# Pooling operands in unused activation tiles, memory statistics two halves later, expert gathers written out

**Profiler page.** The page is one execution under the profiler, slowest core; times in us unless marked ns, Lnnn a source line. Parts: engine busy times, 40 slices in busy tenths (PEclk is TensorE's granted clock), DMA queues, the critical chain, the costliest instruction groups (busy, mean ns, idle before and its releaser), DMA issues.

```text
span 2245.6 us, 29610 instructions
## 1 busy us (share of the span) xinstructions
PE 1880.3 (84%) x11380; PEld 1528.1 (68%) x11380; DVE 1330.6 (59%) x2041; ACT 746.0 (33%) x1174; POOL 927.4 (41%) x1042
## 2 busy tenths in 40 slices
PE   7989877999899988778999797792877677877776
PEld 7989877999899978668999776692333233333332
DVE  6765765665487455557664574359868734534544
ACT  5443332544344334434443354431202112011111
POOL 5512620001552365230005012006677777777773
PEclk9999988999999989889999897796988898998988
DMA  7775633455566555333556343218899999999995
GB/s 239 225 262 170 204 104 112 153 185 206 169 218 196 195 169 157 125 103 127 177 193 202 102 132 124 78 59 313 329 398 386 378 405 401 394 402 401 399 398 208
DMA packets 248219, 516.37 MB, mean 230 GB/s; under 512 B 16017, under 2 KB 157634, under 8 KB 248130
## 3 DMA queue, kind: packets, MB, share of 16 engines
q0 software_dynamic: 83280, 302.06, 35.4%
q1 hardware_dynamic: 164178, 211.92, 28.4%
q10 hardware_dynamic: 672, 1.18, 0.2%
HBM read 509.86 MB, written 5.26 MB: 229 GB/s over the span
## 4 chain that ended last, share of the span: by engine, by line
PE 31%; POOL 28%; issue 21%; DVE 13%; ACT 4%; DMA 3%; POOLq 0%; ACTq 0%; SPq 0%; DVEq 0%
POOL GU L559 10%; POOL GV L559 9%; PE PX L598 5%; PE PX L599 5%; PE PX L600 5%; PE P L598 3%; DVE WL L1386 3%; PE P L599 3%; PE P L600 3%; POOL adaW L480 3%; ACT WH L1022 2%; DMA adaW<-in_w_ada 2%; POOL adaW L482 2%; DVE GU L1951 2%; POOL adaW L484 1%
## 5 line engine op out<-in xcount | busy, mean ns | idle before, releaser
L989 PE MATMUL P<-GV,M 128*128 128x512 f32 x1024 | 509.6, 661 | 149.9 <-ACT M L1342 147.4
L598 PE MATMUL PX<-hTh,WH 128*128 128x256 f32 x2024 | 587.8, 290 | 39.3 <-DVE WL L1386 11.6
L599 PE MATMUL PX<-hTl,WH 128*128 128x256 f32 x2024 | 580.3, 287 | 0.0
L600 PE MATMUL PX<-hTh,WL 128*128 128x256 f32 x2024 | 579.9, 287 | 0.0
L989 PEld LDWEIGHTS P<-GV,M 128*128 128x128 f32 x1024 | 215.5, 214 | 443.1 <-issue 357.7
L1386 DVE TENSOR_TENSOR WL<-WR,WH 128x2048 fp32r<-128x2048 f32 x134 | 320.6, 2392 | 301.6 <-ACT WH L1022 301.5
L1951 DVE CUSTOM_DVE_ANT_0 GU<-GU,PX 128x1024 f32<-128x1024 f32 x256 | 294.8, 1217 | 263.7 <-DMA GU<-in_peer_u,lam 239.4
L598 PEld LDWEIGHTS PX<-hTh,WH 128*128 128x128 f32 x2024 | 396.6, 196 | 47.2 <-issue 27.9
L599 PEld LDWEIGHTS PX<-hTl,WH 128*128 128x128 f32 x2024 | 396.5, 196 | 0.5
L600 PEld LDWEIGHTS PX<-hTh,WL 128*128 128x128 f32 x2024 | 395.9, 196 | 0.0
L1022 ACT ACTIVATE WH<-WR 128x2048 fp32r<-128x2048 f32 x134 | 255.8, 1910 | 391.1 <-PE P L600 201.0
(11 more groups left out here) (282 smaller groups left out, 2117.9 us busy)
## 6 DMA issues: line engine op xcount, KB each, us to landing
WR<-in_ffn_w_up SPq DMA_DIRECT2D x88, 1024.0 KB, 7.5
WR<-in_ffn_w_down SPq DMA_DIRECT2D x44, 1024.0 KB, 6.5
adaW<-in_w_ada POOLq DMA_DIRECT2D x48, 512.0 KB, 4.9
WR<-in_diff_w_in SPq DMA_DIRECT2D x14, 1024.0 KB, 6.5
WR<-in_w_in SPq DMA_DIRECT2D x13, 1024.0 KB, 6.8
WR<-in_mem_w_kv SPq DMA_DIRECT2D x8, 1024.0 KB, 7.7
WR<-in_peer_wq SPq DMA_DIRECT2D x8, 1024.0 KB, 7.8
WR<-in_pool_w_in SPq DMA_DIRECT2D x6, 1024.0 KB, 6.4
```

The costliest lines, as they stand in the source:

```text
L598: mm(o, wh, xh, start=first, stop=False, skip_group_check=skip)
L599: mm(o, wh, xl, start=False, stop=False, skip_group_check=skip)
L600: return mm(o, wl, xh, start=False, stop=last, skip_group_check=skip)
L989: last = mm(P[2 * t + q][:], diag[:, g, i], GV[:, g, i, q * 512:q * 512 + 512], start=False, stop=False, skip_group_check=True)
```

**Starting point.**

| what | before |
|---|---|
| median of 3 runs (lowest to highest) | 2242.32 us (2238.54 to 2247.46) |
| profiled execution, its span | 2246.81 us, 2245.6 us |
| busy TensorE / VectorE / ScalarE / GpSimd, of the span | 84% / 59% / 33% / 41% |
| indirect gathers, GU and GV | 256 + 256, mean 963 and 967 ns of GpSimd |
| GpSimd's queue (software_dynamic) | 302.06 MB, 35.4% of 16 DMA engines' span |
| chain of waits: GpSimd, at the gathers' line | 28%, of it 10% (GU) and 9% (GV) |

**Computes.**

```python
def first_block(...):
    mem_n = rmsnorm(mem, mem_norm_g)
    for i in range(DEPTH):                       # DEPTH = 2: pooling, then differential attention
        kv = mem_n @ mem_w_kv[i]
        x = x + 0.5 * swiglu(rmsnorm(x, norm_g[i, 0]), ffn_w_up[i, 0], ffn_w_down[i, 0])
        h = rmsnorm(x, norm_g[i, 1])
        mix = pool_layer(h, ...)                 # or diff_layer; both begin with proj = h @ w_in
        x = x + mix
        x = x + 0.5 * swiglu(rmsnorm(x, norm_g[i, 2]), ffn_w_up[i, 1], ffn_w_down[i, 1])
    return rmsnorm(x, final_norm_g)

def peer_ffn(h, w_query, sub_keys, u_emb, v_emb):
    ...
    e_idx = jnp.take_along_axis(cand_idx, pos, axis=-1)
    g = jax.nn.softmax(g_s, axis=-1)
    u = u_emb[e_idx]
    act = jax.nn.gelu(jnp.einsum('btd,bthkd->bthk', hc, u), approximate=False)
    return jnp.einsum('bthk,bthkd->btd', g * act, v_emb[e_idx])
```

**Modification.** The pooling layer's two operand parts go to tiles 12 to 19 of actH and actL instead of hTh and hTl, and are made right after the first down projection, together with the squares for its norm. The memory's statistics and what follows from them move by two halves of the down projection. The gathers read the index tile directly, without a copy, and GpSimd's loop of 15 rounds becomes straight code.

```diff
+    CALL_OF = [c for c, (_, hs) in enumerate(ALL_CALLS) for _ in range(16 * len(hs) // NG)]
...
+    def operands(name):
+        if name == "pool_in":
+            return actH[:, 12:12 + KT], actL[:, 12:12 + KT]
+        return hTh, hTl
...
-        def gathers(buf, idx, table, landed, par):
+        def gathers(buf, table, landed, n):
             for i in range(NG):
-                pool.indirect_dma_start(buf[:, par, i, :], None, table,
-                                        bass.IndirectOffsetOnAxis(ap=idx[:, par, i:i + 1], axis=0)).then_inc(landed[par], 16)
+                at = n * NG + i
+                pool.indirect_dma_start(buf[:, n % 2, i, :], None, table,
+                                        bass.IndirectOffsetOnAxis(ap=eidx[:, at:at + 1], axis=0)).then_inc(landed[n % 2], 16)
...
-        with pool.Fori(0, GROUPS - 1) as r:
-
-            for g in range(2):
-                pool.wait_ge(S["dots_ready"], r * 2 + (g + 1))
-                nc.gpsimd.tensor_tensor(small[:, 50 + g:51 + g], small[:, 58:59], small[:, 58:59], ALU.add)
-                nc.gpsimd.tensor_copy(idxu[:, g, :], eidx[:, bass.ds(r * 2 * NG + ((2 + g) * NG), NG)]).then_inc(S["iu_ready"], 1)
-                pool.wait_ge(S["iu_ready"], r * 2 + (g + 3))
-                nc.gpsimd.tensor_tensor(small[:, 52 + g:53 + g], small[:, 58:59], small[:, 58:59], ALU.add)
-                gathers(GU, idxu, ub, u_landed, g)
-                pool.wait_ge(S["v_used"], r * 2 + (g + 1))
-                nc.gpsimd.tensor_tensor(small[:, 54 + g:55 + g], small[:, 58:59], small[:, 58:59], ALU.add)
-                nc.gpsimd.tensor_copy(idxv[:, g, :], eidx[:, bass.ds(r * 2 * NG + ((2 + g) * NG), NG)]).then_inc(S["iv_ready"], 1)
-                pool.wait_ge(S["iv_ready"], r * 2 + (g + 3))
-                nc.gpsimd.tensor_tensor(small[:, 56 + g:57 + g], small[:, 58:59], small[:, 58:59], ALU.add)
-                gathers(GV, idxv, vb, v_landed, g)
+        for n in range(2, 2 * GROUPS):
+            pool.wait_ge(S["index_ready"], CALL_OF[n] + 1)
+            pool.wait_ge(S["dots_ready"], n - 1)
+            gathers(GU, ub, u_landed, n)
+            pool.wait_ge(S["v_used"], n - 1)
+            gathers(GV, vb, v_landed, n)
...
         def mem_statistics(v):
-            if v == 2:
+            if v == 4:
                 pe.wait_ge(S["std_ready"], 1)
                 pe.wait_ge(S["sqs_ready"], NORMS["mem"][2] + 1)
                 mm(P[6][:, 0:T], ones[:], NT[:, 0], start=True, stop=True).then_inc(S["ss_ready"], 1)
...
@@ ScalarE, late_norm
-            if name == "pool_in":
-                act.wait_ge(S["half_used"], phases[name]["U"])
+            xh = operands(name)[0]
...
@@ ScalarE, behind the first feed-forward part (mem_norm: 2 -> 4 and 4 -> 6; VectorE's: 3 -> 5 and 5 -> 7)
         act.wait_ge(S["hl_ready"], 8)
-        for q in range(4):
-            act.wait_ge(S["x_ready"], X_AFTER["down00"] - 4 + q + 1)
-            nc.scalar.activation(NT[:, 2 * q:2 * q + 2], xT[:, 2 * q:2 * q + 2], ACT.Square).then_inc(S["sq_ready"], 1)
+        late_norm("pool_in", X_AFTER["down00"] - 4)
         for v in range(8):
-            split(phases["kv0"]["U"] + v + 1)
-        late_norm("pool_in", X_AFTER["down00"] - 4)
+            split(phases["kv0"]["U"] + v + 2)
...
@@ VectorE
-        ffn(0, 0, None, mem_norm)
-        sum_squares("pool_in")
+        ffn(0, 0, "pool_in", mem_norm)
...
-        for q in range(4):
-            late_lo("pool_in", q)
-        split(phases["pool_in"]["U"] + 1)
```

More of the change, by code:

```diff
@@ L161, in program @@
     dots, gel8, coef8 = (view(MX + at, 2, NG) for at in (5248, 5264, 5280))
-    idxu, idxv = (lam[:, at:at + 2 * NG].rearrange("p (a n) -> p a n", a=2).bitcast(I32) for at in (304, 304 + 2 * NG))
     g2d = view(0, KT, 128)
@@ L189, in program @@
         sk_landed sk_tr sk_ready htok_tr htok_ready htok_moved xtok_tr xtok_ready sk_scores s_ready gdiff_ready gexp_ready gate_ready
-        index_ready dots_ready gelu_ready coef_ready diag_ready v_used iu_ready iv_ready g2_diag g2_tr g2_ready gfin_landed
+        index_ready dots_ready gelu_ready coef_ready diag_ready v_used g2_diag g2_tr g2_ready gfin_landed
         acc_done update_done sqs_ready rstd_made prod_ready rcol_tr rcol_ready m2_ready xf_ready fss_ready fstd_ready y_ready stored peer_free zero_ready""".split()
@@ L564, in _ @@
         pool.wait_ge(S["half_used"], len(half_of))
-        for g in range(2):
-            nc.gpsimd.tensor_copy(idxu[:, g, :], eidx[:, g * NG:g * NG + NG]).then_inc(S["iu_ready"], 1)
-            pool.wait_ge(S["iu_ready"], g + 1)
-            gathers(GU, idxu, ub, u_landed, g)
-        for g in range(2):
-            nc.gpsimd.tensor_copy(idxv[:, g, :], eidx[:, g * NG:g * NG + NG]).then_inc(S["iv_ready"], 1)
-            pool.wait_ge(S["iv_ready"], g + 1)
-            gathers(GV, idxv, vb, v_landed, g)
+        for n in range(2):
+            gathers(GU, ub, u_landed, n)
+        for n in range(2):
+            gathers(GV, vb, v_landed, n)
         pool.wait_ge(S["s_ready"], 8)
         nc.gpsimd.memset(zro, 0.0).then_inc(S["zero_ready"], 1)
-        with pool.Fori(0, GROUPS - 1) as r:
-            for g in range(2):
-                pool.wait_ge(S["dots_ready"], r * 2 + (g + 1))
-                nc.gpsimd.tensor_tensor(small[:, 50 + g:51 + g], small[:, 58:59], small[:, 58:59], ALU.add)
-                nc.gpsimd.tensor_copy(idxu[:, g, :], eidx[:, bass.ds(r * 2 * NG + ((2 + g) * NG), NG)]).then_inc(S["iu_ready"], 1)
-                pool.wait_ge(S["iu_ready"], r * 2 + (g + 3))
-                nc.gpsimd.tensor_tensor(small[:, 52 + g:53 + g], small[:, 58:59], small[:, 58:59], ALU.add)
-                gathers(GU, idxu, ub, u_landed, g)
-                pool.wait_ge(S["v_used"], r * 2 + (g + 1))
-                nc.gpsimd.tensor_tensor(small[:, 54 + g:55 + g], small[:, 58:59], small[:, 58:59], ALU.add)
-                nc.gpsimd.tensor_copy(idxv[:, g, :], eidx[:, bass.ds(r * 2 * NG + ((2 + g) * NG), NG)]).then_inc(S["iv_ready"], 1)
-                pool.wait_ge(S["iv_ready"], r * 2 + (g + 3))
-                nc.gpsimd.tensor_tensor(small[:, 56 + g:57 + g], small[:, 58:59], small[:, 58:59], ALU.add)
-                gathers(GV, idxv, vb, v_landed, g)
+        for n in range(2, 2 * GROUPS):
+            pool.wait_ge(S["index_ready"], CALL_OF[n] + 1)
+            pool.wait_ge(S["dots_ready"], n - 1)
+            gathers(GU, ub, u_landed, n)
+            pool.wait_ge(S["v_used"], n - 1)
+            gathers(GV, vb, v_landed, n)
     @block.tensor
@@ L600, in product, with cols_half @@
             return mm(o, wl, xh, start=False, stop=last, skip_group_check=skip)
-        def cols_half(U, u, E, e, wait_bank=True, pieces=None, between=None):
+        def cols_half(U, u, E, e, wait_bank=True, pieces=None, between=None, name=None):
+            xh, xl = operands(name)
             pe.wait_ge(S["lo_ready"], U + 1)
@@ L616, in cols_half @@
                 last = product(P[4 + e][:, b * 256:b * 256 + 256], WH[:, u, c:c + 128], WL[:, u, c:c + 128],
-                               hTh[:, k], hTl[:, k], k == 0 and (b == 0 or pieces is None), k == KT - 1, pieces is not None)
+                               xh[:, k], xl[:, k], k == 0 and (b == 0 or pieces is None), k == KT - 1, pieces is not None)
             last.then_inc(S["half_used"], 1)
@@ L693, in statistics @@
                 mm(P[6][:, 0:T], ones[:], NT[:, 0], start=True, stop=True).then_inc(S["ss_ready"], 1)
-            cols_half(U, U % 2, E, E % 2, wait_bank=E >= 2, pieces=m)
-            cols_half(U + 1, (U + 1) % 2, E + 1, (E + 1) % 2, wait_bank=E >= 2, between=statistics)
+            cols_half(U, U % 2, E, E % 2, wait_bank=E >= 2, pieces=m, name=name)
+            cols_half(U + 1, (U + 1) % 2, E + 1, (E + 1) % 2, wait_bank=E >= 2, between=statistics, name=name)
         def ffn(i, f, after_first=None, before_down=None):
@@ L767, in half @@
             else:
-                cols_half(p["U"] + j, (p["U"] + j) % 2, p["E"] + j, (p["E"] + j) % 2)
+                cols_half(p["U"] + j, (p["U"] + j) % 2, p["E"] + j, (p["E"] + j) % 2, name=name)
             ada(name, j)
@@ L1055, in late_norm @@
                 for k in (2 * q, 2 * q + 1):
-                    last = nc.scalar.activation(hTh[:, k], xT[:, k], copy, scale=cols[:, gain + k:gain + k + 1])
+                    last = nc.scalar.activation(xh[:, k], xT[:, k], copy, scale=cols[:, gain + k:gain + k + 1])
                 last.then_inc(S["hh_ready"], 1)
@@ L1059, in late_norm @@
                     split(0)
-            split(phases[name]["U"] + 1)
-            if name != "pool_in":
-                for q in range(4):
-                    nc.scalar.activation(NT[:, 2 * q:2 * q + 2], xT[:, 2 * q:2 * q + 2], ACT.Square).then_inc(S["sq_ready"], 1)
+            split(phases["kv0" if name == "pool_in" else name]["U"] + 1)
+            for q in range(4):
```

(15 more changed lines are left out.)

**After the run.** Faster: a run takes 1.7% less time than it did.

| what | before | after |
|---|---|---|
| median (lowest to highest), 4 runs each | 2240.43 us (2237.36 to 2247.46) | 2204.52 us (2199.08 to 2206.91) |
| ratio, with 95% interval | | 0.9832 (0.9802 to 0.9862) |
| span of the profiled execution | 2245.6 us | 2203.6 us |
| first expert gather issued at | 1524.7 us | 1500.3 us |
| from the first gather to the end | 720.9 us | 703.3 us |

The kernel is 36 us faster, 1.7% by the ratio.

A forecast was written before the change was run, and what follows sets the result against it. TensorE was taken to limit the first down and memory projections, GpSimd's gather issues the expert stage. 2242 - 16 - 12 = 2214 us, 8 times in 10 between 2194 and 2230 us.

The forecast's parts named there:

- 16 us at TensorE's two waits: First down projection and memory projections: nearly all of both waits, 14 us, plus about 2 us of lower clock, would go.
- 12 us in the expert stage: Expert stage, sixty loop batches: without GpSimd's pauses 29 us at most, of which a bit over a third, 12 us, was counted.
- the DMA engines as the next limit: Expert stage: DMA already busy, share 1.02 at 400 GB/s, 420 in the best stretch; gathers without pauses ask for 418.
- The waits of 6.7 and 8.2 us: TensorE before the memory statistics' matmul and the pooling layer's first product: nearly all of both would go, 14 us.
- the clock behind them: TensorE leaves such a wait at a lower clock, the matmul behind taking 700 ns in the mean: about 2 us gained.
- should hide behind the first memory half: Between down projection and memory projection: VectorE's added work should be covered by the first memory half; no size given.
- Copies, waits and loop taken as one: GpSimd's expert batches: 10.52 us against 10.03 for eight gathers; the 0.49 us are index copies, waits and the loop.
- The way to the other side: Expert stage: fetching some 480 straight-code issues stalls GpSimd 0.9 us per batch, adding 24 us net; time near 2250 us.

**Why the prediction was right, and where its terms were off.**

The prediction said 2214 us, by 16 us at TensorE's two waits and 12 us in the expert stage. Measured were 2204.52 us, 36 us less than before instead of 28. The direction, the two places and the DMA engines as the next limit were right; the second term was too small, and one assumption inside the first was wrong.

**The main cause.** About half of the gain is GpSimd's pace in the expert stage. Its loop spent 10.52 us on each batch of 8 gathers while the DMA engines could move one in 10.23 us (410 GB/s). In the kernels that keep the loop the time from the first gather to the end is 720.0 to 720.9 us; with the gathers written out it is 701.1 to 704.2 us. With only the gathers rewritten the kernel took 2218.4 us instead of 2241.8, and that stretch fell from 720.9 to 701.1 us (in the whole change to 703.3). The other half is TensorE's two waits in the first layer: with only the later statistics and the moved pooling operands the kernel took 2222.8 us instead of 2240.2, 17.4 us less. Ratios 0.9895 and 0.9926 multiplied give 0.9822, the whole change has 0.9832: within their intervals these two halves add up.

**The waits of 6.7 and 8.2 us.** TensorE waited 6.7 us before the memory statistics and 8.2 us before the pooling layer's first product. Both waits went as forecast. What was undersized is the clock behind them: forecast about 2 us for both. With the later statistics alone TensorE is 9.1 us ahead where 6.7 us of waiting are gone, so the stretch at the lower clock costs 2.4 us. Two windows around the start of the third half of the down projection, before (the end of the wait and what follows) and after (no wait); the clock is the third number from the end, 0.50 is 1.2 GHz, 1.00 is 2.4 GHz:

```profile
165.40:172.20 6.80, 4.61 (x19) 4.46 (x20) 1.98 (x3) 0.00 (x0) 0.00 (x0) 0.50 0.86 308
```

```profile
160.00:166.80 6.80, 6.80 (x59) 6.80 (x58) 3.99 (x3) 2.12 (x2) 0.00 (x0) 1.00 0.13 28
```

With the pooling operands alone TensorE wins 8.4 us between the seventh memory half and the pooling layer's first product, and 1.9 us more over the products behind it. The clock gave 2.4 and 1.9 us, some 4 us together, twice the estimate.

**VectorE's added work "should hide behind the first memory half".** This step of the prediction failed. The pooling layer's low parts come ahead of the split of the second memory half, and TensorE waits 2.9 us for it (0.6 us before) and then runs at half clock; with only the later statistics and the pooling operands changed it is 4.0 us. The stretch behind that wait in the kernel after:

```profile
223.20:226.60 3.40, 3.16 (x15) 3.16 (x16) 3.33 (x5) 0.25 (x1) 0.74 (x1) 0.50 0.81 253
```

The same work at VectorE also takes longer where GpSimd adds at the same time: a pair of these low parts took 2.53 us beside GpSimd's additions and 0.86 us after them, in the kernel with only these two parts changed. The later statistics, by themselves, shorten the memory projections by 4.7 us, and the pooling operands take that away. So the two parts are worth less together, 17.4 us, than one by one, 15.6 and 10.9 us. That the term of 16 us came out close to the 17.4 measured (13 to 20 by the interval) is luck in part: the undersized clock and this wait work against each other.

**The expert stage, 12 of 29 us.** That GpSimd set the pace and the DMA engines would cap the gain was right. The share was mis-sized: 17.6 us came in the whole change and 19.8 us with the gathers alone, not 12. The 400 GB/s at a DMA share of 1.02 were read as nearly full, and a bit over a third was a guess; the cap is 410 GB/s. At that rate a batch is 0.29 us shorter (10.52 to 10.23 us), which makes 17.4 us in 60 batches. With half of TensorE's matmuls left out there, the rate stayed at 410 GB/s and a group at 20.47 us, so it is the DMA engines and not the matmuls that limit now. A share over 1 did not tell how far the rate could still rise (1.02 at 400 GB/s, 1.03 at 410); the landing's delay said more. Before, the last gather of a U batch took 5.5 to 7.6 us to land, at the stage's end as at its start; after, it takes 6.7 us at the start and 13.2 us at the end, because GpSimd issues faster than the engines move.

**Copies, waits and loop taken as one.** The prediction put the whole 0.49 us down to all of them. By the batches, 0.31 us are the loop, its waits and the guard operations, and 0.27 us the copies with theirs. With the index copies put back in straight code the kernel took 2206.4 us, 2 us from the whole change, and 704.2 us from the first gather to the end instead of 703.3: the loop and its guard operations were what could be won, the copies fit into what the DMA engines leave free anyway.

**The way to the other side** was straight code that stalls GpSimd's fetch by 0.9 us in each batch. It did not happen: from 1600 to 2160 us of the kernel after, the gaps ahead of gathers for which the profile shows no wait (total, times, longest) are at most 0.3 us each.

```profile
POOL GU L565 <- issue: 64.4, 211, 0.3
POOL GV L565 <- issue: 63.8, 209, 0.3
```

**What to carry to other kernels.**

Where an engine paces transfers that it issues, compare its period with bytes over the best rate, and watch the delay from issue to landing: here it was steady while the issuer was the limit and grew once the transfers were. Past that point cheaper issuing bought next to nothing: the copies could have stayed, for 0.9 us in the expert stage by the traces.

A wait of the bounding engine is worth more than its length where a stretch at lower clock follows it: 9.1 us for a wait of 6.7 us here. Before moving work ahead into another engine's order, look what that engine does next for the bounding one: the pooling operands' early low parts delayed the very next weight split.

**What the runs showed of the hardware.**

VectorE's operations with two inputs took longer where GpSimd added at the same time: 2.27 against 0.69 us and 1.40 against 0.42 us for additions, and 3.87 against 2.29 us for a split of a weight half. It goes both ways: with the later statistics alone a split was hardly slowed (2.43 us, from 218.10 us on), and GpSimd's last addition, which takes 0.46 us elsewhere, took 2.38 us beside it.

```profile
218.10 2.43 DVE L1386 TENSOR_TENSOR WL<-WR,WH 128x2048 fp32r<-128x2048 f32 x1 [2.51 <-ACT WH L1022]
```

```profile
218.46 2.38 POOL L486 TENSOR_TENSOR adaS<-adaW 128x128 f32<-128x128 f32 x1
```

The Trainium skill, page SBUF — State Buffer, section SBUF: two separate sides, tells of a pair of ports that VectorE and GpSimd share as an exclusive lock, for VectorE operations with two SBUF inputs against a GpSimd operation that reads SBUF. The trace agrees so far that operations with two inputs slowed at that time, and that the split of 3.87 us ended 2.15 us after the GpSimd addition beside it (222.48 us), about its usual length.

Gathers of 4 KB rows level off at 409 to 410 GB/s in four kernels, whatever GpSimd's pace (9.94 or 10.21 us a batch) and TensorE's load; one window of the kernel with the index copies put back has 390. What sets this rate no run here shows. The Trainium skill, page DMA: Bandwidth & Descriptors, section Where 436 GB/s comes from, has a ceiling of 435 GB/s at the SBUF's ports, and some 358 GB/s per core as what binds between HBM and SBUF. By the first figure a batch would take 9.6 us (an estimate, 4.19 MB over 435 GB/s) and GpSimd, at 9.94 us, would still be the limit; the second is exceeded here. 410 GB/s were measured, and that decides.

Single executions differ in granted clock, and by several microseconds in time, in work that no run here changes. The stretch of the second layer's differential attention, the same instructions before, with the gathers alone rewritten, and in the kernel after, in windows:

```profile
833.60:1019.60 186.00, 149.72 (x1001) 134.15 (x1000) 108.86 (x129) 77.36 (x146) 72.75 (x57) 0.87 0.37 119
```

```profile
832.80:1012.10 179.30, 142.69 (x1002) 128.12 (x1001) 109.48 (x129) 77.28 (x146) 74.89 (x57) 0.92 0.38 123
```

```profile
811.90:993.80 181.90, 145.87 (x995) 130.48 (x995) 107.03 (x129) 77.65 (x147) 73.86 (x57) 0.89 0.38 123
```

They are 186.0, 179.3 and 181.9 us long, at a mean granted clock of 0.87, 0.92 and 0.89. A comparison of two single traces carries such a difference in it, so some 4 us of the 24.4 us ahead of the first gather are of this kind.
